# The front of the expert mixer: one-hots in batches, gate builds interleaved with query and expert tiles

**Trace summary.** How to read it: one execution, slowest core, us unless ns; L and a number is a source line. 1 busy time by engine, 2 the same in 40 slices (tenths; PEclk the granted TensorE clock), 3 DMA queues, 4 the chain that set the end, 5 groups by cost and what they waited for, 6 DMA issues and landing times. The chain is left out here.

```text
span 4169.3 us, 43148 instructions
## 1 busy us (share of the span) xinstructions
PE 3257.5 (78%) x14355; PEld 2148.0 (52%) x14355; DVE 2504.9 (60%) x5178; ACT 660.0 (16%) x1698; POOL 1150.7 (28%) x1085
## 2 busy tenths in 40 slices
PE   8899878966799999998107977893889999999700
PEld 3433856855556656664003464782666665566300
DVE  0276734366467566577892063627546666666898
ACT  0112001233111111111111041221311111111111
POOL 0001000067223333333450010033733333233443
PEclk9999988955899999999658998896699999999855
DMA  7225012131989988998892101213498998899887
GB/s 292 87 75 205 2 42 103 36 81 41 346 360 370 409 359 354 410 378 349 336 376 91 40 2 41 103 36 81 102 389 358 374 411 358 352 404 379 345 324 290
DMA packets 366800, 988.89 MB, mean 237 GB/s; under 512 B 150556, under 2 KB 185046, under 8 KB 300814
## 3 DMA queue, kind: packets, MB, share of 16 engines
q0 software_dynamic: 73760, 536.91, 31.8%
q1 hardware_dynamic: 292846, 449.57, 30.1%
HBM read 950.72 MB, written 35.68 MB: 237 GB/s over the span
## 5 line engine op out<-in xcount | busy, mean ns | idle before, releaser
L1873 POOL DMA_INDIRECT pages<-in_uv,pages x512 | 818.1, 1598 | 1454.2 <-DVEq L1903 1324.1
L2103 PE MATMUL banks<-h_chan,u_ring 128*128 128x256 f32 x4096 | 936.7, 383 | 51.2 <-DMA u_ring<-in_uT 31.5
L1901 DVE SCALAR_TENSOR_TENSOR gain_row<-pages,gain_row 128x1024 f32<-128x1024 f32 x508 | 652.6, 1285 | 447.3 <-ACTq L2010 401.6
L2103 PEld LDWEIGHTS banks<-h_chan,u_ring 128*128 128x128 f32 x4096 | 786.7, 192 | 261.0 <-issue 127.1
L1912 DVE CUSTOM_DVE_ANT_0 pages<-pages,h_tok 128x1024 f32<-128x1024 f32 x512 | 605.8, 1221 | 14.2 <-issue 9.7
L2123 PE MATMUL banks<-mod_rows,h_tok 128*128 128x512 f32 x1024 | 471.1, 605 | 60.5 <-DVE h_tok L1944 60.4
L2123 PE MATMUL banks<-mod_rows,h_chan 128*128 128x512 f32 x1024 | 475.9, 609 | 52.8 <-DVE h_chan L1944 45.5
L1816 POOL TENSOR_SCALAR mod_rows<-c_rows,mod_rows 128x128 f32<-128x128 f32 x512 | 298.9, 605 | 438.2 <-ACTq L1989 397.1
L2123 PEld LDWEIGHTS banks<-mod_rows,h_tok 128*128 128x128 f32 x1024 | 198.2, 194 | 265.7 <-issue 259.8
L2123 PEld LDWEIGHTS banks<-mod_rows,h_chan 128*128 128x128 f32 x1024 | 199.1, 196 | 263.6 <-issue 248.1
L2093 PE MATMUL banks<-mod_rows 128*128 128x128 f32 x1024 | 276.3, 430 | 20.1 <-DVE mod_rows L1814 2.9
(11 more groups left out here) (275 smaller groups left out, 2762.4 us busy)
## 6 DMA issues: line engine op xcount, KB each, us to landing
u_ring<-in_uT SPq DMA_DIRECT2D x256, 512.0 KB, 8.8
mod_rows<-in_uv SPq DMA_DIRECT2D x256, 512.0 KB, 8.9
pages<-in_ada_w SPq DMA_DIRECT2D x24, 2048.0 KB, 7.9
gate_grid<-pages SPq DMA_DIRECT2D x8, 4096.0 KB, 20.8
pages<-in_peer_w_q SPq DMA_DIRECT2D x8, 2048.0 KB, 15.0
mod_rows<-gate_grid SPq DMA_DIRECT2D x32, 512.0 KB, 8.3
cond<-gate_grid SPq DMA_DIRECT2D x32, 512.0 KB, 7.6
pages<-in_diff_w_qkv SPq DMA_DIRECT2D x6, 2048.0 KB, 7.9
```

Of the source, the lines that this page charges most:

```text
L1873: pool.indirect_dma_start(uv[s], None, uv_tab, bass.IndirectOffsetOnAxis(ap=experts[:, slot:slot + 1], axis=0))\
L1901: dve.scalar_tensor_tensor(acc[:, :], v_row, weight[:, slot:slot + 1], acc[:, :], ALU.mult, ALU.add)
L2103: last = pe.matmul(core.psum[:, 4 + i % G_RING, 0:DT], u_tiles[:, i % U_RING, d, :], core.hT[:, d, SPLIT:S], start=(d == 0), stop=(d == KD ...
```

**Starting point.**

| what | value |
|---|---|
| median of three runs | 4166.92 us |
| the profiled execution, its own time | 4171.15 us |
| its span | 4169.3 us |
| TensorE, VectorE, ScalarE, GpSimd busy | 78%, 60%, 16%, 28% |
| mean granted clock of TensorE | 0.869 |
| front of layer 0: first query matmul to the second value tile of the loop | 672.15 to 1100.21 us |
| front of layer 1, the same two points | 2626.43 to 3053.58 us |

**Reference program.**

```python
q = (hb @ w_q).reshape(128, 8, 2, 128)
s = jnp.einsum('thpc,pnc->thpn', q, subkeys)          # 8 heads x 2 sides x 128 keys
s1, i1 = lax.top_k(s[:, :, 0], 16); s2, i2 = lax.top_k(s[:, :, 1], 16)
cand = (s1[..., :, None] + s2[..., None, :]).reshape(128, 8, 256)
top_s, top_i = lax.top_k(cand, 16)
e = i1[top_i // 16] * 128 + i2[top_i % 16]            # 128 experts of 16384 for each token
gate = jax.nn.softmax(top_s)
act = gelu(einsum('thkd,td->thk', u_tab[e], hb)) * gate
return einsum('thk,thkd->td', act, v_tab[e])
```

**Change tried.** It reorders the front and changes how the one-hots are made.

- TensorE runs six phases, not eight, ahead of the first turning. The last two phases' eight query tiles are put behind every second build group of groups 0 to 15, hidden tiles 0 to 6 behind every second group from 17 on, and hidden tiles 7 to 13 behind every second group from 33 on (`filler`). ScalarE's list follows the same order.
- Query tiles have two PSUM banks (2 and 3) and builds two (0 and 1).
- VectorE writes one-hots for eight tokens at a time: a comparison of 128x1024 elements, and for the first key a multiplication by the gates of the same size. GpSimd still writes the second key's token by token, but signals once for eight tokens; in block 3, three of eight batches of the second key are VectorE's too.
- The rings hold 16 tokens.
- VectorE writes the one-hots of block 2 between the halves of the choices of block 3: in each quarter of `choose`, two batches ahead of the second top 16 and two behind it.
- SyncE stores the first 4 MB after group 15 and the second after group 31, between the loads of u. GpSimd's first four gathers wait for the stores of one half of the staging area only.
- The loop and its plan (`PACE` is 4) stay as they are.

```diff
-HOT_RING = 8
+HOT_RING = 16
+HOT_BATCH = 8
+Q_BANKS = 2
+EARLY_PHASES = 6
+PACE = 4
...
         dve.tensor_copy(wheref, where)
         dve.drain()
+        if between is not None:
+            between()
         top16(dve, rows_of(cand, heads), rows_of(work, heads), rows_of(top, heads), rows_of(top_at, heads))
...
-    hot_first = core.mod[:, 2, :].rearrange("p (n k) -> p n k", n=HOT_RING)
-    hot_second = core.mod[:, 3, :].rearrange("p (n k) -> p n k", n=HOT_RING)
+    hot_first = core.mod[:, 0:2, :].rearrange("p a (n k) -> p (a n) k", k=KEYS)
+    hot_second = core.mod[:, 2:4, :].rearrange("p a (n k) -> p (a n) k", k=KEYS)
...
+    def filler(g):
+        if g % 2 == 0:
+            return []
+        if g < CHUNK_BUILDS:
+            return [("query", EARLY_PHASES * TILES + g // 2)]
+        if g < BLOCK_BUILDS:
+            i = (g - CHUNK_BUILDS) // 2
+            return [("hidden", i)] if i < FIRST_RUN else []
+        i = FIRST_RUN + (g - BLOCK_BUILDS) // 2
+        return [("hidden", i)] if i < RUN else []
+    def hot_room(engine, n):
+        t = n * HOT_BATCH
+        if t >= HOT_RING:
+            engine.wait_ge(built, (t + HOT_BATCH - HOT_RING) // BUILD)
+    def by_vector(n):
+        return n * HOT_BATCH >= P and n % 8 in (2, 5, 7)
+    def plain_count(n, vector):
+        return sum(by_vector(m) == vector for m in range(n + 1))
+    def hot_batch(dve, ring, m, n):
+        t = n * HOT_BATCH
+        hot = ring[:, t % HOT_RING:t % HOT_RING + HOT_BATCH, :]
+        shape = [P, HOT_BATCH, KEYS]
+        dve.tensor_tensor(hot, over(columns, shape, 1), over(by_slot[:, m, t:t + HOT_BATCH], shape, 2), ALU.is_equal)
+        dve.drain()
+        return hot, over(by_slot[:, 2, t:t + HOT_BATCH], shape, 2)
...
+            for i in range(U_RING):
+                load_u(i)
+            store_gates(0)
+            for i in range(U_RING, FIRST_RUN + U_RING):
+                load_u(i)
+            store_gates(1)
+            for i in range(FIRST_RUN + U_RING, RUN):
+                load_u(i)
+            store_gates(2)
+            store_gates(3)
...
-            pool.wait_ge(turned_read, 1)
-            for t in range(P):
-                hot_pair(pool, t, 1).then_inc(hot_b, 1)
-            pool.wait_ge(turned_read, 2)
-            for t in range(P, 2 * P):
-                hot_pair(pool, t, 1).then_inc(hot_b, 1)
-            for s in stored:
-                pool.wait_ge(s, 16 * (DT // CHUNK // 2))
+            for n in range(DT // HOT_BATCH):
+                if n * HOT_BATCH % P == 0:
+                    pool.wait_ge(turned_read, n * HOT_BATCH // P + 1)
+                if by_vector(n):
+                    continue
+                hot_room(pool, n)
+                for t in range(n * HOT_BATCH, (n + 1) * HOT_BATCH):
+                    last = pool.tensor_scalar(hot_second[:, t % HOT_RING, :], columns, by_slot[:, 1, t:t + 1], None,
+                                              ALU.is_equal)
+                last.then_inc(hot_b, 1)
             for slot in range(len(GATHERED) * SLOTS):
                 s = slot % UV_SLOTS
+                if slot % 4 == 0 and slot < UV_SLOTS:
+                    pool.wait_ge(stored[slot // 4], 16 * (DT // CHUNK // 2))
...
+            def weighted_hots(first, last):
+                for n in range(first, last):
+                    hot_room(dve, n)
+                    hot, gate = hot_batch(dve, hot_first, 0, n)
+                    dve.tensor_tensor(hot, hot, gate, ALU.mult)
+                    dve.drain().then_inc(hot_a, 1)
+                    if by_vector(n):
+                        hot_batch(dve, hot_second, 1, n)
+                        dve.sem_inc(hot_b_dve, 1)
+            def middle(c):
+                if c == 0:
+                    dve.wait_ge(turned_read, 1)
+                weighted_hots(4 * c, 4 * c + 2)
+            for c in range(QUARTERS):
+                dve.wait_ge(scores_ready, c + 1)
+                choose(DENSE[0] * QUARTERS + c)
+            for c in range(QUARTERS):
+                settle(DENSE[0] * QUARTERS + c)
+            for c in range(QUARTERS):
+                choose(DENSE[1] * QUARTERS + c, lambda: middle(c))
+                weighted_hots(4 * c + 2, 4 * c + 4)
+            for c in range(QUARTERS):
+                settle(DENSE[1] * QUARTERS + c)
+            dve.wait_ge(turned_read, 2)
+            weighted_hots(P // HOT_BATCH, 2 * P // HOT_BATCH)
...
-            act.sem_inc(q_read, TILES)
...
-            for c in range(QUARTERS):
-                evict(QUARTERS + c)
+            for c in range(QUARTERS - 1):
                 exps(DENSE[0] * QUARTERS + c)
+            evict(QUARTERS)
+            exps(DENSE[0] * QUARTERS + QUARTERS - 1)
+            evict(QUARTERS + 1)
             take_turned(0)
-            for n in range(FIRST_RUN):
-                hidden(n)
-            take_built(0)
-            for c in range(QUARTERS):
-                exps(DENSE[1] * QUARTERS + c)
+            for g in range(BLOCK_BUILDS):
+                take_built(g)
+                for kind, i in filler(g):
+                    if kind == "query":
+                        evict_query(i // TILES, i % TILES)
+                        if i % TILES == TILES - 1:
+                            evict_scores(i // TILES)
+                    else:
+                        hidden(i)
+                if g % CHUNK_GROUPS == CHUNK_GROUPS // 2 - 1:
+                    exps(DENSE[1] * QUARTERS + g // CHUNK_GROUPS)
             take_turned(1)
-            take_built(1)
+            for g in range(BLOCK_BUILDS, 2 * BLOCK_BUILDS):
+                take_built(g)
+                for kind, i in filler(g):
+                    hidden(i)
             exps(0)
-            for n in range(FIRST_RUN, RUN):
-                hidden(n)
...
+            def build(g):
+                if g >= 2:
+                    pe.wait_ge(built_read, g - 1)
+                t = g * BUILD
+                pe.wait_ge(hot_a, t // HOT_BATCH + 1)
+                if by_vector(t // HOT_BATCH):
+                    pe.wait_ge(hot_b_dve, plain_count(t // HOT_BATCH, True))
+                else:
+                    pe.wait_ge(hot_b, plain_count(t // HOT_BATCH, False))
+                for i in range(BUILD):
+                    s = (t + i) % HOT_RING
+                    last = pe.matmul(core.psum[:, g % 2, i * P:(i + 1) * P], hot_second[:, s, :], hot_first[:, s, :],
+                                     start=True, stop=True)
+                last.then_inc(built, 1)
...
-            turn_choices(0)
-            for i in range(FIRST_RUN):
-                hidden(i)
-            build(0)
-            turn_choices(1)
-            build(1)
-            for i in range(FIRST_RUN, RUN):
-                hidden(i)
+            for n in range(EARLY_PHASES):
+                for j in range(TILES):
+                    query(n, j)
+                score(n)
+            for b in range(len(DENSE)):
+                turn_choices(b)
+                pe.wait_ge(turned_read, b + 1)
+                for g in range(b * BLOCK_BUILDS, (b + 1) * BLOCK_BUILDS):
+                    build(g)
+                    for kind, i in filler(g):
+                        if kind == "query":
+                            query(i // TILES, i % TILES)
+                            if i % TILES == TILES - 1:
+                                score(i // TILES)
+                        else:
+                            hidden(i)
```

More of the change, by code:

```diff
@@ L1652, in by_head, with choose @@
         return ap.rearrange("p (h s) -> p h s", h=heads)
-    def choose(k):
+    def choose(k, between=None):
         b, quarter = k // QUARTERS, k % QUARTERS
@@ L1820, in _, with load_u @@
         def _(sp):
-            for i in range(RUN):
+            def load_u(i):
                 if i >= U_RING:
@@ L2052, in _, with query @@
         def _(pe):
-            for n, (blocks, c) in enumerate(phases):
+            def query(n, j):
+                blocks, c = phases[n]
                 tokens = slice(blocks[0] * P, (blocks[0] + 2) * P)
```

94 lines of the change are left out of this document (34 added, 60 removed).

**Predicted.** TensorE, GpSimd and VectorE were taken to bound the front in turn. Block 3's builds ending at 976 plus 48 gave 1024 against 1100.2, 76 us less a layer, 152 in both: 4015 us, range 3945 to 4095.

**Outcome.** The kernel now needs 3.4% less time.

| | before | after |
|---|---|---|
| median | 4166.78 us (4162.03 to 4170.08, four runs) | 4023.38 us (4016.25 to 4027.51, four runs) |
| the profiled execution, its own time | 4171.15 us | 4026.32 us |
| granted clock of TensorE | 0.869 | 0.887 |

The ratio is 0.9655, 95% interval 0.9637 to 0.9673: 143 us less. The forecast was 4015. The forecast had 76 us less in each front; it came out as 75 in layer 0 and 73 in layer 1. But steps inside the sum missed by 7 to 13 us with opposite signs, so that part of the agreement is luck, and the hold-up between VectorE and GpSimd, which the forecast charged to VectorE, fell nearly all on GpSimd.

The account below looks back on a forecast made before the run.

Parts of the forecast that it names:

- the hold-up between VectorE and GpSimd: In block 2's builds, 13 VectorE operations a quarter may each wait for a GpSimd operation, adding nothing to 7.8 us.
- Start of the first builds: Front of layer 0: six phases end near 768, turning and copying take 2.4 us, builds can start at 770.5.
- Block 2 among the choices: Block 2's one-hots among block 3's choices: four quarters of 30.5 us, ending at 886, between 871 and 903.
- the middle: Block 2's quarter taken as 30.5 us, midway between 26.8 (no operation waits) and 34.6 (each waits for GpSimd).
- Second turning: Between blocks 2 and 3: about 5 us of settling and turning, builds from 891, the old 65.35 us idle gone.
- Block 3: Block 3's builds: 85 us, the middle of 70 and 102, ending at 976; TensorE bounds the first eight batches, 41.6.
- the floor: Lower end for block 3's second eight batches, bound by one-hots with engines overlapping only in part: 30 us.
- full exclusion: Rival, chance 0.22: VectorE and GpSimd one-hots wait for whole operations; quarters of 34.6 us, block 3 takes 102, total 4083 us.
- Last build to first value tile: From last build to the steady loop: gate load 7 us forward, 10 us off, 48 us instead of 57.9.
- The loop and the rest: The loop and all other stretches keep their instructions and limits: no change in time.
- no blocking: Rival, chance 0.18: one-hots overlap freely, clock stays high; quarter 27.5 us, block 3 takes 70, total 3961 us.
- Half clock: Rival, chance 0.07: builds hold TensorE at 1.2 GHz; block 2 takes 178 us, block 3 124, slower at 4219 us.

Follow-up runs that it names:

- e4: All eight query phases put ahead of the first turning again, with no filler for builds 0 to 15, against the changed kernel: 4087.63 us.
- e7: GpSimd's first gather made to wait for all four stores, against the changed kernel: 4025.98 us, ratio 0.9661 to the kernel before.
- e6: Hidden tiles 7 to 13 and their loads of u put behind all builds of block 3, against the changed kernel: 4047.47 us in one run.
- e8: 16 hidden tiles in advance and three early loads of u, against the changed kernel with eight narrow fused first-key operations a batch: 4018.37 us.
- e1: In block 3 VectorE reads turned keys and gates from PSUM, one SBUF input instead of two, against the changed kernel: 3988.08 us in one run.
- e5: VectorE writes all block 2 one-hots before block 3's choices, without interleaving, against the changed kernel: 4129.44 us in one run.

**Why the prediction was right, and where not.**

The time was right; the steps were right in part, and two large misses cancelled. The places from the first query, predicted and measured, in layer 0 (the 216 is the end of block 2 and the four divisions that the working has behind it):

| step | predicted | measured |
|---|---|---|
| first turning | 96 | 95.4 |
| first build of block 2 | 98.4 | 105.5 |
| VectorE through block 2's one-hots and block 3's choices | 214 | 202.7 |
| second turning | 216 | 211.1 |
| first build of block 3 | 219 | 220.3 |
| last build ends | 304 | 305.6 |
| first value tile | 352 | 353.1 |

- *Start of the first builds*: the turning was right, the step from it to the first build missed by 7 us. TensorE waits for eight one-hots of GpSimd and not for one, and that batch took 8 us under VectorE's operations. The working had priced the copy alone. It cost little, as VectorE, which bounds the stretch, started at 97.4.
- *Block 2 among the choices*: VectorE bounds it (its waits above) and TensorE's fillers are free, as said and shown by e4. A quarter is 27.8 us (820.77 - 792.97), not 30.5:

```profile
792.97 1.22 DVE L1850 TENSOR_TENSOR mod_rows<-c_rows,mod_rows 128x1024 f32<-128x1024 f32 x1 [0.17 <-issue]
...
820.77 1.22 DVE L1850 TENSOR_TENSOR mod_rows<-c_rows,mod_rows 128x1024 f32<-128x1024 f32 x1 [0.17 <-issue]
```

  The wrong term is the 13 VectorE operations (14: a choice has six of two inputs, not five) of which the middle lets each wait 0.3 us for GpSimd. The eight wide ones don't wait here, and the short ones of a choice lose 0.8 us together. That is 11 us less than forecast by the end of block 2.
- *Second turning*: the working had 5 us from there to the first build of block 3, and it is 17.6: 3.5 us of divisions, 4.9 until TensorE has done its last hidden tile and the last batch's builds and ScalarE has copied them, and 9.2 from the turning to the build, 8.68 of them waiting for GpSimd's first batch. The tile, VectorE's last division, the builds and their copies, from the timeline:

```profile
882.90 4.40 PE L2197 MATMUL banks<-h_chan,u_ring 128*128 128x256 f32 x16
885.23 0.19 DVE L1709 TENSOR_TENSOR pages<-pages 128x32 f32<-128x32 f32 x1
887.13 1.95 PE L2185 MATMUL banks<-mod_rows 128*128 128x128 f32 x16
888.23 1.91 ACT L2077 COPY pages<-banks 128x512 f32<-128x512 f32 x2 [0.51 <-PE banks L2185]
```

  The working had neither TensorE's last tile nor a wait for GpSimd's first batch. The hold-up was priced on VectorE's operations, where it is small, and not on GpSimd's, for which TensorE waits after each turning. That the two misses, 11 and 13 us, cancel is luck.
- *Block 3*: 85.3 us, 85 predicted, but as the middle between two ends and not for its parts. The first eight batches were about right: 43.2 us against 41.6, with TensorE nearly full. The last eight took 42.1 us, where the floor said 30 and full exclusion some 60. The 85 was the middle between two ends, and no part of the working gave the 42; it is luck that the middle fits.
- *Last build to first value tile*: 47.5 us, 48 predicted, by another way, which is luck again. The gate load was not brought forward; it landed in 3.8 us instead of 18.1. e7 shows that the store could have been quicker and that it wouldn't have helped.
- *The loop and the rest*: nothing, as said: 904.7 and 905.3 us in layer 0, and 4 us less in layer 1.

Of the rivals, *no blocking* and *full exclusion* each had half of the truth: blocking is real and lasts up to nearly a whole wide operation for GpSimd, but costs VectorE little. *Half clock* was refuted by the windows: 0.90 and 0.93 where TensorE has fillers, 0.77 where it hasn't. (Against that rival the working said that hidden tiles ran at 0.99; the window of the earlier trace rows holds queries and scores alone.) The gather's 0.94 against 1.92 us did point the right way, and it was a GpSimd operation that was lengthened there too; the two VectorE operations beside it took 2.69 us, which gave no reason to price the hold-up on VectorE.

**What to carry to other kernels.**

When one engine's work can be placed under another's, first find which list bounds the stretch: here 28 us of queries went under VectorE's work for nothing, seven expert tiles went between the builds of block 3 at a gain (24 us against e6's one run), and interleaving the one-hots with the next block's choices removed an idle stretch of 65 us. Before making VectorE's operations wide, count their SBUF inputs: eight narrow fused ones were as fast and hardly held GpSimd up, worth 44 us. When two engines hold each other up, price it on the one that the next engine waits for. And a transfer or a tile taken ahead can make the loop start sooner and be paid back in it, as in e7 (the DMA engines were full) and e8 (its ring most likely was).

**What the runs showed of the hardware that was not expected.**

- The hold-up between VectorE and GpSimd was uneven: GpSimd's 0.60 us grew to 1.66 at most in the changed kernel (0.601 on average in e1, with one input of VectorE in PSUM), and VectorE's 1.23 us to 1.36 in five of 140, to 1.45 in e5.
- Beside GpSimd's one-hots, VectorE's short operations grew most by share: 128x32 with two inputs from 0.19 to 0.42 us, a cast of the same size from 0.18 to 0.37.
- An input from PSUM cost VectorE nothing: 1.221 us against 1.226.
- The last store of 4 MB landed in 20.7 us without gathers beside it (e7) and in 30.3 us beside four gathers of 1 MB; the gate load issued behind it landed in 3.8 us both times.
